# State products of a gated linear attention layer: 32-column tiles round four column groups

**Profiler page.** The page is one execution under the profiler, slowest core; times in us unless marked ns, Lnnn a source line. Parts: engine busy times, 40 slices in busy tenths (PEclk is TensorE's granted clock), DMA queues, the critical chain, the costliest instruction groups (busy, mean ns, idle before and its releaser), DMA issues.

```text
span 735.3 us, 12546 instructions; the slowest of 8 cores (719.8 to 735.3 us)
## 1 busy us (share of the span) xinstructions
PE 671.8 (91%) x4545; PEld 402.4 (55%) x4545; DVE 288.3 (39%) x509; ACT 229.4 (31%) x482; POOL 220.1 (30%) x292
## 2 busy tenths in 40 slices
PE   4988789999999999999779998699899999999995
PEld 2447455667665675656446665356565554444442
DVE  1577667721002024335323434333433554334334
ACT  2576655520132121111114433129621121121122
POOL 4734435300012028546334645143231110000001
PEclk8999899999999999999999999899999999999998
DMA  8975313998007989978593477699909922335432
GB/s 239 290 190 215 109 73 55 181 151 154 6 1 137 142 147 163 180 154 162 133 149 57 72 115 102 116 128 156 148 9 233 166 79 86 144 115 196 148 115 115
DMA packets 62092, 98.02 MB, mean 133 GB/s; under 512 B 2640, under 2 KB 47440, under 8 KB 57296
## 3 DMA queue, kind: packets, MB, share of 16 engines
q0 software_dynamic: 48528, 44.17, 43.9%
q1 hardware_dynamic: 13504, 53.04, 21.5%
HBM read 125.49 MB, written 15.89 MB: 192 GB/s over the span
## 4 chain that ended last, share of the span: by engine, by line
PE 62%; DMA 16%; ACT 6%; DVE 5%; issue 5%; POOL 4%; SPq 1%; DVEq 0%; ACTq 0%; POOLq 0%
PE P L339 20%; PE P L772 17%; PE P L345 12%; DMA ss<-S0f 8%; DMA ck<-ckT 2%; PE P L474 2%; DMA S0f<-s 2%; DMA xf<-xpre 2%; PE T L363 1%; DMA bias_s<-biasS 1%; PE P L521 1%; PE P L395 1%; PE P L755 1%; PE P L649 1%; POOL Sb L1540 1%
## 5 line engine op out<-in xcount | busy, mean ns | idle before, releaser
L339 PE MATMUL P<-hT,W 128*128 128x384 bf16 x1392 | 239.4, 329 | 4.1 <-ACT branchT L863 3.6
L339 PEld LDWEIGHTS P<-hT,W 128*128 128x128 bf16 x1392 | 136.7, 99 | 90.8 <-issue 8.7
L772 PE MATMUL P<-wo,branchT 128*128 128x512 bf16 x576 | 124.6, 379 | 0.0
L345 PE MATMUL P<-W,hT 128*128 128x384 bf16 x576 | 95.1, 326 | 0.0
L772 PEld LDWEIGHTS P<-wo,branchT 128*128 128x128 bf16 x576 | 56.3, 98 | 67.5
L345 PEld LDWEIGHTS P<-W,hT 128*128 128x128 bf16 x576 | 56.1, 98 | 36.3
L863 ACT ACTIVATE branchT<-P 128x384 bf16<-128x384 f32 x48 | 23.2, 491 | 107.3 <-PE P L339 103.1
L1381 DVE TENSOR_TENSOR ysl<-P,xres 128x512 f32<-128x512 f32 x36 | 24.9, 691 | 75.0 <-PE P L772 75.0
L1049 ACT ACTIVATE xres<-ysl 128x2048 f32<-128x2048 f32 x8 | 15.3, 1910 | 95.3 <-DVE ysl L1381 95.3
L1521 POOL TENSOR_SCALAR Vp<-vb,blockmask 128x768 bf16<-128x768 bf16 x16 | 38.4, 2397 | 6.0 <-PE P L610 6.0
L1418 POOL DMA_DIRECT2D W<-w_in x14 | 16.5, 1178 | 67.5 <-PE P L339 54.3
(11 more groups left out here) (191 smaller groups left out, 902.9 us busy)
## 6 DMA issues: line engine op xcount, KB each, us to landing
W<-w_in POOLq DMA_DIRECT2D x13, 1536.0 KB, 18.4
xf<-xpre SPq DMA_DIRECT2D x8, 1024.0 KB, 16.7
xf<-xp SPq DMA_DIRECT2D x8, 1024.0 KB, 4.9
wo<-w_out POOLq DMA_DIRECT2D x4, 2048.0 KB, 34.7
xres<-xp SPq DMA_DIRECT2D x8, 1024.0 KB, 5.7
yp<-ysl SPq DMA_DIRECT2D x8, 1024.0 KB, 4.3
S0f<-s SPq DMA_DIRECT2D x16, 288.0 KB, 6.1
ss<-S0f SPq DMA_DIRECT2D x16, 288.0 KB, 5.4
```

Source lines behind the costliest of these rows:

```text
L339: ins = pe.matmul(P[b][0:m, 0:n], lhsT=w[:, k, c0:c0 + m], rhs=act_T[:, k, t0:t0 + n], start=(k == 0), stop=(k == 15))
L345: ins = pe.matmul(P[b][:, 0:n], lhsT=act_T[:, k, t0:t0 + 128], rhs=w[:, k, c0:c0 + n], start=(k == 0), stop=(k == 15))
L772: ins = pe.matmul(P[b][:, 0:512], lhsT=branchT[:, k, t * 128:(t + 1) * 128], rhs=wo[q][:, k, :], start=(k == 0), stop=(k == 15))
```

**Old kernel.**

| what | value |
|---|---|
| median of 3 runs | 741.11 us (741.11 to 744.81) |
| profiled execution, its own time | 736.38 us |
| its span (slowest core; all cores) | 735.3 us (719.8 to 735.3) |
| PE busy over the span | 671.8 us (91%) |
| DVE / ACT / POOL busy | 39% / 31% / 30% |
| stretch 169 to 177.2 us (initial state) | PE busy 8.20 of 8.20 us |
| stretch 177.2 to 279 us | PE busy 98.33 of 101.80 us |
| stretch 279 to 370 us (sample steps) | PE busy 84.94 of 91.00 us, DMA share 0.82 |
| stretch 370 to 480 us (chunks) | PE busy 93.19 of 110.00 us, DMA share 0.68 |
| chain that ended last, by line | PE L339 20%, PE L772 17%, PE L345 12%, DMA ss<-S0f (state stores) 8%, DMA S0f<-s (state loads) 2% |

**Task.**

```python
def step(s, inp):
    q_i, k_o, v_i, dec = inp
    o = jnp.einsum('bihd,bhde->bihe', q_i, s)
    s = dec[..., None] * s + jnp.einsum('bjhd,bjhe->bhde', k_o, v_i)
    return s, o
```

**Patch.** The pieces are replaced by twelve tiles of 32 key rows, one for each block c and column group g; QUADS names the head each tile belongs to. A product of 96 output partitions becomes three of 32, one of 64 becomes two, and neighbours in the order always lie in different column groups. In the initial state the loop over k moves outside the four groups. The updates go block by block in place of head by head. The number of products goes from 96 to 192 in the initial state and from 6 to 12 in each of the 16 sample steps and 8 chunks. Banks, semaphores and readers are the same.

```diff
-PIECES = [[(0, 0, 96)], [(0, 96, 32), (1, 0, 64)], [(1, 64, 64), (2, 96, 32)], [(2, 0, 96)]]
-
 HEAD = [[(0, 0)], [(1, 0), (2, 1)], [(3, 1), (4, 2)], [(5, 2)]]
+QUADS = [(c, g, head) for c, heads in enumerate(((0, 0, 0, 1), (1, 1, 2, 2), (3, 3, 3, 2))) for g, head in enumerate(heads)]
...
-            for h in range(4):
-                for c, r0, rn in PIECES[h]:
-                    dst = P[sB][r0:r0 + rn, 0:192] if c == 2 else P[sA][r0:r0 + rn, c * 192:(c + 1) * 192]
-                    for k in range(16):
-                        ins = pe.matmul(dst, lhsT=M[:, k, c * 128 + r0:c * 128 + r0 + rn], rhs=wv[h // 2][:, k, (h % 2) * 192:(h % 2 + 1) * 192],
+            for c in range(3):
+                for k in range(16):
+                    for _, g, h in QUADS[4 * c:4 * c + 4]:
+                        r0 = 32 * g
+                        dst = P[sB][r0:r0 + 32, 0:192] if c == 2 else P[sA][r0:r0 + 32, c * 192:(c + 1) * 192]
+                        ins = pe.matmul(dst, lhsT=M[:, k, c * 128 + r0:c * 128 + r0 + 32], rhs=wv[h // 2][:, k, (h % 2) * 192:(h % 2 + 1) * 192],
                                         start=(k == 0), stop=(k == 15))
...
-                for h in range(4):
-                    for c, r0, rn in PIECES[h]:
-                        dst = P[uB][r0:r0 + rn, 0:192] if c == 2 else P[uA][r0:r0 + rn, c * 192:(c + 1) * 192]
-                        ins = pe.matmul(dst, lhsT=kobs[:, c * 128 + r0:c * 128 + r0 + rn], rhs=Vp[s % 2][:, h * 192:(h + 1) * 192], start=True, stop=True)
+                for c, g, h in QUADS:
+                    r0 = 32 * g
+                    dst = P[uB][r0:r0 + 32, 0:192] if c == 2 else P[uA][r0:r0 + 32, c * 192:(c + 1) * 192]
+                    ins = pe.matmul(dst, lhsT=kobs[:, c * 128 + r0:c * 128 + r0 + 32], rhs=Vp[s % 2][:, h * 192:(h + 1) * 192],
+                                    start=True, stop=True)
```

More of the change, by code:

```diff
@@ L633, in chunk @@
                 uA, uB = take(("cA", ci)), take(("cB", ci))
[L634 to L637, removed]
+                for c, g, h in QUADS:
+                    r0 = 32 * g
+                    dst = P[uB][r0:r0 + 32, 0:192] if c == 2 else P[uA][r0:r0 + 32, c * 192:(c + 1) * 192]
+                    ins = pe.matmul(dst, lhsT=kob[ci % 2][:, c * 128 + r0:c * 128 + r0 + 32], rhs=vb[:, ci, h * 192:(h + 1) * 192],
+                                    start=True, stop=True)
                 ins.then_inc(S["st_mm"], up("st_mm", ci))
```

**Estimate beforehand.** The prediction took TensorE, busy 91% of the span, to bound the kernel, with state transfers nearly as long in the sample steps. Savings of 3.4 + 3 + 2.6 = 9 us took 741.1 to 732 us, range 726 to 738.

**Effect.** New time over old: 0.986, so faster.

| | before | after |
|---|---|---|
| median of 4 runs | 741.11 us (740.76 to 744.81) | 732.34 us (728.99 to 733.63) |
| ratio, 95% interval | | 0.986 (0.982 to 0.989) |
| profiled execution, its own time | 736.38 us | 731.76 us |
| spans of the cores | 719.8 to 735.3 us | 718.9 to 730.7 us |

The change makes the kernel 8.8 us faster by the medians; the ratio compares means, and by it the gain is 10.5 us (about 8 to 13). A few executions in the experiments were slow, with one die at a lower granted clock; ratios, intervals and mean spans leave them out, while the medians of the experiments count them, which moves none by more than 0.5 us. The execution of before that was profiled was a quick one: it lies 4.7 us under its median, so the two profiles differ by less (4.6 us) than the timed runs.

What follows compares the result with a forecast made beforehand.

Steps and rivals of the forecast that it cites:

- The initial state: TensorE's initial state: 192 half-width tiles at 20 to 34 ns take 4.8 us, saving 3.4 us, all on the path.
- The step: Inference from the rank-16 gate projection, 48 ns a product over four column groups: products in different column groups overlap.
- An update: State update on TensorE: twelve small products take 0.42 us, not 0.87 for six that each change tile; saving 0.45 us.
- The sample steps: 16 sample steps: 3 of 7.2 us kept, since the state transfer chain is nearly as long as TensorE's work.
- The chunks: Eight chunk updates: 2.6 of 3.6 us kept, since key loads also end some waits there.
- The rival, tiles that don't overlap: All 480 tiles cost 84 ns each; initial state grows 7.9 us, each update 0.14 us; 752 us; slower given 0.03.
- The sum: Whole kernel: savings of 3.4 + 3 + 2.6 = 9 us, from 741.1 to 732 us, range 726 to 738.

**Why the prediction was right, and where it missed.**

The main cause of the measured outcome is that TensorE needs less time for the same products: 4.0 us less in the initial state and 0.41 us less in each of 24 updates, 13.8 us in all, of which the kernel kept 8.8 us by the medians (741.11 to 732.34 us, ratio 0.986, 0.982 to 0.989). There are two mechanisms, overlap of column groups in the initial state and products of one width in the updates, and a limit: in the sample steps state transfers keep the time that TensorE saves.

- **The initial state, forecast 4.8 us, a saving of 3.4.** It took 4.1 us from start to start, a saving of 4.0. The step was right: products in different column groups run side by side, 21 ns each where the old ones took 84. With the same small tiles but the 16 products of one group in a row it took 12.5 us, most of them 83 ns apart, so the overlap is what saves. With the initial state changed alone the kernel took 737.6 us against 744.15: nothing behind it took the saving back.
- **An update, forecast 0.42 us in place of 0.87, a saving of 0.45.** It took 0.37 us, but its first tile starts 0.09 us later behind the full-width products, so the saving is 0.41 us. The size was nearly right, the cause was not: the prediction put the 145 ns a product down to every product changing tile. But in the new update every product changes tile too, and two old ones of 64 columns in different tiles started within 5 ns of each other. Nor was overlap needed: six products of full width in a row, 83 ns apart, took 0.49 us, and a step's state products with its update 0.99 us against 0.96 with the tiles and 1.37 before. What the old update lost was the change of width: 0.17 to 0.20 us from start to start where it changed between 96, 32 and 64 columns, 0.08 between two full-width products. The Trainium skill, TensorEngine Tiling (Array Packing), section Key Properties, says "Mode switching requires drain: Changing tiling mode (not just tile) drains the TensorE". This trace agrees: a product in a free column group waited as well if its width was another, while from 128 to 96 columns nothing was lost (0.08 us); that the engine empties first is not shown. The late first tile behind the full-width products is such a change too, from 128 to 32 columns, and the new kernel still pays it.
- **The sample steps, forecast to keep 3 of 7.2 us.** The direction was right, the size was not: the stretch shrank by 0.7 us as the mean of the cores (86.1 to 85.4), and by about 1 us over all profiles. TensorE's idle time in it grew from 3.2 to 7.6 us, and 1.1 us more went to a lower granted clock. SyncE stores a state, waits for the store, loads a later one into the same buffer, and VectorE copies it; the wait for that copy went from 2.0 to 6.3 us per core. With the stores cut to 16 of 128 rows the stretch fell to 77.9 us and the kernel to 721.65 us. So the transfer chain was as long as TensorE's work already, and not only nearly as long, which the old profile allowed to see: on the slowest core state stores and loads were 58% and 17% of what the stretch's chain of waits was made of. This is the term that was mis-sized.
- **The chunks, forecast to keep 2.6 of 3.6 us.** Their own stretch shrank by all of it, 3.9 us. With the chunk updates changed alone the kernel took 737.13 us against 744.15. In the profile of the whole change the stretch behind the chunks is 3.9 us longer than in the one profile of before: TensorE waited 6.2 us per core for the last sample's keys in place of 3.5, and on the slowest core the granted clock was then 0.61 for 6 us, mostly the lower level of 1.2 GHz. Such a give-back was forecast, as key loads that end waits; the clock was not thought of. How much of it the change causes is not shown: over all profiles this stretch is 140.7 us with the old chunk updates and 141.9 us with shorter ones, and it varies by nearly 3 us among profiles of either kind.
- **The rival, tiles that don't overlap, 752 us,** did not come. Even its nearest form, with the tiles of one column group in a row, took 740.73 us against 744.15: its initial state lost 4.4 us, but its updates were as quick, as TensorE started four of their tiles within some 40 ns in that order too.
- **The sum, 732 us, range 726 to 738.** 732.34 us was measured. It was met partly because misses cancelled, a larger saving in the initial state and a smaller one in the sample steps, and that it was met to 0.3 us is luck. The two profiles alone show 3.5 us as the mean of the cores and 4.6 us on the slowest. The profiled execution of before was 4.7 us under its median, so they can't account for the whole 8.8 us. Averaged over all profiles, old products against new (for the sample steps those with full stores), the stretches give 4.0 us in the initial state, about 1 in the sample steps and 3.5 in the chunks, less 1.2 behind them: 7.3 us. Each part changed alone gained 4.9 to 7.0 us by the medians, more than its stretch shows; why is left open. No profile was kept of the runs of before that they are compared with, and the scatter of the waits for transfers, some microseconds from core to core, is as large as what is missing.

**What to carry to other kernels.**

Keep products of one width together on TensorE: look in the timeline for groups whose products start 0.17 us or more apart where others with the same data start 0.08 us apart, and see whether the width of the output (96, 64, 32) changes between them; several of one width, even full width with work thrown in, can be cheaper than a mix. Where tiles of 32 columns are needed, let neighbours in the order lie in different column groups when the runs are long. Before counting a saving on a busy TensorE, follow the chain of waits through the stretch: if it runs through transfers, the stretch keeps the transfers' length. And keep more than one profile of the kernel before, from the same chip: here stretches whose code was the same differed by 2 to 4 us between profiles.

**What the runs showed of the hardware.**

- A change of product width between 96, 64 and 32 columns costs about 0.1 us on TensorE: 0.17 to 0.20 us from start to start, against 0.08, for products of 192 columns of data. From 128 to 32 it is 0.17 us too; from 128 to 96 columns it costs nothing (0.08 us). A change of column group at one width costs nothing: two products of 64 columns started within 5 ns of each other.
- Tiles of 32 columns in runs of 16 of one column group took 65 ns each, and in runs of three 32 ns, where a full-width product of the same data takes 82 to 84. Within a long run starts are 83 ns apart, and the last four products go side by side with the next run's; in runs of three, four tiles start within some 40 ns. So even an order by group overlaps in part, most of all in short runs. The Trainium skill, TensorEngine Tiling (Array Packing), section Key Properties, says that different tiles can execute weight loads and products in parallel; the round order agrees, 21 ns each.
- After an idle stretch of about 8 us the granted clock stood at 0.61 for the next 6 us of full work; so this wait cost more than its length. The loss is not fixed by the length: in the stretch with waits of 5.4 and 8.4 us for the same keys, on cores of two other kernels, a granted clock below 1 took 1.4 and 5.8 us, and in one with a wait of 3.1 us nothing.
